# A decoder layer on eight cores: 128 MB of its weight stream in loads of 8 MB instead of 2 MB

## What was changed

With 172 pieces, of which 8 are end pieces, `near_end` is 160 and `last_large` is 144. So pieces 16 to 143 come as 16 loads of 8 pieces (8 MB, 64 KB of each row) instead of 64 loads of 2 pieces (2 MB, 16 KB of each row). A large load fills half of the ring: slots 0 to 7 or 8 to 15. For a large load the bytes on their way may be 16 MB, for all others still 4 MB. The loads of pieces 0 to 15 and from 144 on keep their sizes. The layout in memory, the ring, and all that the other engines do stay as they are; TensorE's wait for the first piece of a load now covers eight pieces.

```diff
--- before.py
+++ after.py
@@ -38,6 +38,8 @@
 
 SINGLES = 4
 
+LARGE = 8
+
 Load = namedtuple("Load", "first count")
 
 
@@ -66,8 +68,12 @@
 def loads_of(stream):
     loads, i = [], 0
     near_end = len(stream) - sum(p.kind == "e" for p in stream) - SINGLES
+    last_large = (near_end - 16) // LARGE * LARGE
     while i < len(stream):
-        count = 1 if i >= near_end else 2
+        if 2 * LARGE <= i < last_large:
+            count = LARGE
+        else:
+            count = 1 if i >= near_end else 2
         loads.append(Load(i, count))
         i += count
     return loads
@@ -126,7 +132,8 @@
 
     def landed_before(n):
 
-        return min(m for m in range(-1, n) if AT[n + 1] - AT[m + 1] <= IN_FLIGHT)
+        window = 2 * LARGE * PIECE_COLS if LOADS[n].count == LARGE else IN_FLIGHT
+        return min(m for m in range(-1, n) if AT[n + 1] - AT[m + 1] <= window)
 
     def source(n):
```

## What the kernel has to compute

```python
D_MODEL, SEQ, HEAD_DIM, N_HEADS, N_KV, D_FF = 2048, 512, 64, 32, 4, 5632   # BATCH = 1, DEPTH = 1

def swiglu_ffn(x, w_gate_up, w_down):
    g, u = jnp.split(x @ w_gate_up, 2, axis=-1)
    return (jax.nn.silu(g) * u) @ w_down

def reference(x, a_w_in, a_sinks, a_w_out, ..., ln_g, ln_b, ffn_w_gate_up, ffn_w_down):
    y = swa_sink_attention(x, a_w_in[0], a_sinks[0], a_w_out[0])
    x = layer_norm(DEEPNORM_ALPHA * x + y, ln_g[0, 0], ln_b[0, 0])
    return layer_norm(DEEPNORM_ALPHA * x + swiglu_ffn(x, ffn_w_gate_up[0], ffn_w_down[0]), ln_g[0, 1], ln_b[0, 1])
```

## Baseline

| | |
|---|---|
| time, median of 3 runs | 532.9 us (532.59 to 533.41) |
| the profiled execution | 533.88 us, span of its slowest core 532.1 us |
| spans of the eight cores | 528.7 to 532.1 us |
| granted TensorE clock, mean by core | 0.924 to 0.942 |
| TensorE busy | 394.0 us (74%) |
| DMA | 178.66 MB, mean 336 GB/s; weight queue 97.5% of 16 engines' span |
| loads of 2048 KB | 80, median 12.1 us from issue to landing |

### Profiler output for the unedited kernel

How to read it: one execution, slowest core, us unless ns; L and a number is a source line. 1 busy time by engine, 2 the same in 40 slices (tenths; PEclk the granted TensorE clock), 3 DMA queues, 4 the chain that set the end, 5 groups by cost and what they waited for, 6 DMA issues and landing times.

```text
span 532.1 us, 4188 instructions; the slowest of 8 cores (528.7 to 532.1 us)
## 1 busy us (share of the span) xinstructions
PE 394.0 (74%) x1824; PEld 146.0 (27%) x1824; DVE 35.8 (7%) x115; ACT 32.2 (6%) x81; POOL 23.8 (4%) x42
## 2 busy tenths in 40 slices
PE   5799989976788685786767677666767675686765
PEld 1343434522222331321312223212213122132221
DVE  2001223104000000000000000000000000000003
ACT  0000223300010000000000000000000000000010
POOL 6820000000000000000000000000000000000000
PEclk9999999998988989978898979899888989998999
DMA  8999999999999999999999999999999999999994
GB/s 247 331 344 342 345 347 336 344 347 344 344 339 349 342 341 352 337 346 342 344 341 347 345 342 344 336 345 347 349 340 347 340 350 329 347 341 355 340 337 145
DMA packets 13993, 178.66 MB, mean 336 GB/s; under 512 B 1556, under 2 KB 1812, under 8 KB 3096
## 3 DMA queue, kind: packets, MB, share of 16 engines
q1 hardware_dynamic: 13824, 178.32, 97.5%
q10 hardware_dynamic: 152, 0.08, 0.1%
HBM read 177.87 MB, written 0.52 MB: 335 GB/s over the span
## 4 chain that ended last, share of the span: by engine, by line
DMA 96%; PE 1%; DVE 1%; issue 0%; SPq 0%; DVEq 0%
DMA raw<-in_w_rows 96%; PE ps L605 1%; PE ps L617 0%; DVE y_row L551 0%; DVE y_row L538 0%; SPq L281 0%; PE ps L705 0%; DVEq L135 0%; SPq L271 0%; SPq L270 0%; DVE stats L483 0%; DVE meanvar L486 0%; SPq L283 0%; DVE stats L472 0%; DVE rstd L492 0%
## 5 line engine op out<-in xcount | busy, mean ns | idle before, releaser
L595 PE MATMUL ps<-raw,x1t 128*64 128x512 f32 x704 | 187.0, 680 | 80.6 <-DMA raw<-in_w_rows 79.8
L595 PEld LDWEIGHTS ps<-raw,x1t 128*64 128x64 f32 x704 | 55.6, 154 | 204.5 <-issue 116.5
L605 PE MATMUL ps<-raw,hm 128*64 128x384 f32 (+2 forms) x480 | 78.6, 470 | 31.1 <-DMA raw<-in_w_rows 31.0
L605 PEld LDWEIGHTS ps<-raw,hm 128*64 128x64 f32 x480 | 33.2, 140 | 82.0 <-issue 63.4
L605 PE MATMUL ps<-raw,o_cols 128*64 128x512 f32 x128 | 30.0, 599 | 4.1 <-DMA raw<-in_w_rows 4.1
L516 DVE TENSOR_TENSOR hm<-sg,ps 128x256 f32<-128x256 f32 x11 | 4.6, 422 | 371.0 <-ACT sg L379 371.0
L595 PE MATMUL ps<-raw,head 128*64 128x512 f32 x128 | 29.4, 598 | 0.0
L372 ACT ACTIVATE gu_rows<-ps 128x512 f32<-128x512 f32 x11 | 6.6, 597 | 327.7 <-PE ps L595 327.7
L312 POOL TENSOR_SCALAR bias<-head 64x192 f32<-64x192 f32 x32 | 21.9, 685 | 6.2 <-DMA head<-in_head 3.6
L580 PE MATMUL ps<-raw 128*128 128x512 f32 x32 | 16.6, 668 | 5.5 <-DMA raw<-in_w_rows 5.5
L605 PEld LDWEIGHTS ps<-raw,o_cols 128*64 128x64 f32 x128 | 8.9, 136 | 20.3 <-issue 16.9
(11 more groups left out here) (77 smaller groups left out, 106.1 us busy)
## 6 DMA issues: line engine op xcount, KB each, us to landing
raw<-in_w_rows SPq DMA_DIRECT2D x80, 2048.0 KB, 12.1
raw<-in_w_rows SPq DMA_DIRECT2D x4, 1024.0 KB, 10.8
raw<-in_w_rows SPq DMA_DIRECT2D x4, 512.0 KB, 11.5
raw<-in_w_rows SPq DMA_DIRECT2D x2, 768.0 KB, 12.0
raw<-in_x_halo SPq DMA_DIRECT2D x1, 1024.0 KB, 8.7
head<-in_head SPq DMA_DIRECT2D x1, 632.0 KB, 5.6
raw<-in_w_rows SPq DMA_DIRECT2D x2, 256.0 KB, 11.7
out_rows<-y_row SPq DMA_DIRECT2D x1, 256.0 KB, 2.1
```

Source lines behind the costliest of these rows:

```text
L595: step = nc.tensor.matmul(ps[half(h), bank, :], lhs(piece.part, b), slot[:, columns(2 * b + h)], start=first, stop=last)
L605: step = nc.tensor.matmul(ps[half(h), bank, 0:width], lhs, slot[:, cols], start=first, stop=last)
```

## On the chip

New time over old: 1.0256, so slower.

The kernel changed takes 546.83 us (545.09 to 548.91), the kernel before 532.95 us beside it: a ratio of 1.0256, 95% interval 1.024 to 1.0273. It is slower by 13.9 us, where 534.7 us (529.5 to 539) was forecast. The profiled execution took 548.91 us, the longest of the six; the span of its slowest core (core 5, the same as before) is 547.1 us, 15.0 us above that of before, and the eight cores lie at 536.8 to 547.1 us.

What follows compares the result with a forecast made beforehand. The weight stream (DMA) was taken to bound the kernel nearly everywhere. 532.9 + 0.8 + 2 = 535.7 us, less about 1 us for a chance that longer rows stream better, gave 534.7 us, range 529.5 to 539.

Steps and rivals of the forecast that it cites:

- the three places: Tight places for DMA: pieces 16 to 23 in attention, around the first layer norm, and the end of the large loads.
- the steady stretch: A load takes 24.3 us, its eight pieces cost TensorE about 15 us, so the queue stays full.
- The end is unchanged: Behind the last weights: TensorE catches up at the end, and the tail is unchanged.
- the three terms: Idle DMA: about 0.8 us in attention, none stated at the first layer norm, 2 us after the last large load.
- 3 us to spare: Around the first layer norm: TensorE has about 3 us to spare; no loss was added.
- The release: Attention: pieces 16 to 23 used near 106.3 us, or near 108 us with a slower clock after the long wait.
- The load in flight: Attention: it lands near 109 us, with about 0.8 us lost.
- The drain: End of large loads: first 2 MB load waits for the last large landing; queue dry once, restart and uneven engines 2 us.
- the rate: Weight stream: no row shows whether 64 KB rows beat 16 KB; nothing taken, then about 1 us off for some chance.
- its way to a faster kernel: Weight stream: 64 KB rows lift the rate by 1% over 128 MB, 3.9 us off, 531.8 us; faster 0.28.
- The two stretches cited for a DMA share of 0.99 to 1.00: Kernel before, through attention: DMA share 0.99 to 1.00 at 341 to 344 GB/s, TensorE only following.

## Review

### Why the prediction was wrong

**The main cause of the 13.9 us.** DMA runs dry three times: in the attention (near 105 us), behind the first layer norm (near 160 us) and behind the last large load (near 461 us). A load fills half of the ring, so it cannot be issued until TensorE has used the other load's eight pieces to the last; at the end the window holds the next load back until everything has landed. With this schedule and every load back at 2 MB and 16 KB rows the kernel still took 1.0208 (1.0178 to 1.0238) of the kernel before, against 1.0256 (1.024 to 1.0273) with the change: four fifths of the loss, with no large row in it. With large loads kept out of attention and layer norm the ratio was 1.0141, with the last spell alone removed (the next two loads may go while the last large one is on its way) 1.0187, with both edits 1.0061; and with 84 of TensorE's 192 matmuls on pieces 16 to 39 left out, all loads as in the change, 1.0170. In that last kernel the loads went out before the ones in flight had landed, and 100 to 200 us carried 338 and 337 GB/s in place of 313 and 299.

**What was right.** The prediction said slower, named the three places, and said that the steady stretch keeps the queue full. From 200 to 450 us the kernel changed moved 342 GB/s at a DMA share of 1.00, against 344 before. The end is unchanged, as forecast: behind the last weights TensorE took 1.98 us, before 1.95 us.

**The step that failed: the size of the three terms.** The prediction put the losses at 0.8 us in the attention, nothing around the first layer norm (3 us to spare) and 2 us at the end of the large loads. In stretches of 50 us around them the bytes fell short by 4.8, 6.3 and 6.1 us. By experiment, the first two together are worth 4.6 us (less TensorE work) to 6.4 us (no large loads there), the last 3.7 to 3.9 us, so 8.3 to 10.3 us in all where 2.8 us was forecast. The direction held and the size did not.

- *Attention.* The release was forecast for 106.3 to 108 us; it came at 108.33 us, so that part was good. The load in flight was forecast to end near 109 us; yet DMA had almost nothing left from 105 us on. It had been queued while the load before it was still under way, which landed at 84.5 us; 8 MB at 344 GB/s take 24.4 us, to 108.9 us, so some 4 us' worth of its bytes had moved by then (an estimate). Where TensorE had less to do and the next load went out at 101.92 us, the load in flight landed only near 110 us, since the bytes of two loads mix once both are queued. A load's landing with another one behind it is thus no measure of when the engines run out; the queue has to be refilled well before it.
- *Layer norm.* The 3 us to spare were eaten twice. The load with pieces 32 to 39, issued at 108.33 us into an empty queue, landed near 137.4 us, while one load's 24.3 us behind the 109 us of the forecast gives about 133 us. And TensorE was slower: pieces 32 to 35 took 8.94 us and 36 to 39 took 10.94 us, against 7.30 us and 8.78 us before, 3.8 us more together. The granted clock was 0.79 and 0.64 in these two bursts; over 150 to 200 us it was 0.71, before 0.93. The load behind it went out at 162.49 us, with DMA dry since about 159.5 us. At the durations of before it would have gone out near 158.7 us (an estimate), less than 1 us ahead of the dry spell.
- *The end of the large loads.* The drain was seen, and priced at 2 us from a store of 256 KB that landed 2.1 us after its issue. DMA moved nothing from 461 to 464 us and ran at 0.63 to 467 us. The price of a dry queue is not the latency of one small transfer but the whole stretch from where the engines thin out to where all sixteen are busy again. The Trainium skill, DMA: Bandwidth & Descriptors, section "Anatomy of one DMA — SWDGE (gpsimd) path", puts a fixed cost of about 2 us on a DMA issued from GpSimd, most of it completion; these loads are issued from SyncE, and the one spell that could be taken away alone was worth 3.7 us.

**A smaller step that failed: the rate.** The prediction took nothing for 64 KB rows, then took about 1 us off for a chance that they stream faster, and its way to a faster kernel (531.8 us) rested on that. No run shows them faster. (The two stretches cited for a DMA share of 0.99 to 1.00 both show 1.00; the 0.99 is the granted clock of one of them. No term hangs on it.) Rows of 16 KB in the same schedule took 1.0208 instead of 1.0256, and, with no dry spell, 0.9985 instead of 1.0061: 0.5 to 0.8%, 2.6 to 4.1 us. Each of these pairs was run on two different chips, and in the first the intervals almost touch, so that rows are the second cause is likely and its size is rough. An estimate from one chip alone says the same: 547.88 us with the last spell alone removed, plus the 3.9 us that removing it was worth there beside late large loads (545.42 to 541.52 us), make 551.8 us for the change, against 549.33 us in 16 KB rows, 2.5 us, with an error of about the same size. Part of the second pair is not the rate: on the slowest core with 64 KB rows TensorE took 4.86 us behind the last weights, against 1.98 us with 16 KB rows. Why longer rows should stream slower, with the engines as busy, stays open. The rule of the same page of the Trainium skill, section "Bandwidth", to batch transfers to at least 1 MiB is met by the loads in question in both kernels, with 2 MB and 8 MB; here no run shows a gain of 8 MB over 2 MB.

### What to carry to other kernels

When a load grows, the ring does not: count it in loads. With two halves the DMA has as slack only the time of one load less the slowest eight pieces of the consumer, so look at the stage with the most work between its pieces (attention, layer norm), not at the mean, and add up what a late landing and a slower clock do to the next stage. And when load sizes change along a stream, check the window at the seam: here a limit of 4 MB behind a load of 8 MB drained the queue once, for some 4 us. In these runs the engines were already busy at 0.99 to 1.00, and requests four times as large won nothing.

### What the runs showed of the hardware

TensorE's clock fell although its work was the same. With eight pieces in one go the granted clock of the slowest core over 200 to 450 us was 0.75, before 0.92; 64 matmuls in one go took 13.95 us at full clock and up to 18.86 us here. Within a burst it steps from 0.50 to 0.81 (a piece of 3 us that holds both reads 0.68) and stays there, with TensorE busy all the time (the kernel changed, core 5):

```profile
440.00:443.00 3.00, 3.00 (x10) 0.87 (x8) 0.00 (x0) 0.00 (x0) 0.00 (x0) 0.50 0.99 350
443.00:446.00 3.00, 3.00 (x12) 0.99 (x10) 0.00 (x0) 0.00 (x0) 0.00 (x0) 0.68 1.03 371
446.00:449.00 3.00, 3.00 (x14) 1.08 (x12) 0.00 (x0) 0.00 (x0) 0.00 (x0) 0.81 0.98 350
449.00:452.00 3.00, 3.00 (x14) 1.05 (x12) 0.00 (x0) 0.00 (x0) 0.00 (x0) 0.81 1.06 371
```

0.50 is the lower level, 1.2 GHz, after a wait for data. The 0.81 is neither of the two levels. The Trainium skill, TensorE: Matmul & The Clock Gate, section "Seeing it yourself", tells of a peak-current limit that takes a whole die to 13/16 of the clock when several of its cores run dense matmuls; the number agrees. The whole die does not: on the kernel changed core 1 (first line) had the full clock in a burst while core 2 of the same die (second line) had 0.81, and both held these levels, with TensorE busy, from 464 to 485 us.

```profile
464.00:467.00 3.00, 3.00 (x20) 1.11 (x18) 0.00 (x0) 0.00 (x0) 0.00 (x0) 1.00 1.01 431
```

```profile
464.00:467.00 3.00, 3.00 (x22) 1.38 (x20) 0.00 (x0) 0.00 (x0) 0.00 (x0) 0.81 1.05 355
```

Behind 467 us of the same burst core 0 stood at 1.00 and core 3 at 0.81, so the cores of a die went two and two. No run here takes that limit away, so what sets the 0.81 stays open.

The cores share what DMA reads from. From 461 to 464 us core 0 of the kernel changed was in its third dry spell (first line), and core 1, which had its own behind it (second line; it was dry from 452 to 455 us), ran far above the 344 GB/s of the steady stretch:

```profile
461.00:464.00 3.00, 2.84 (x8) 1.11 (x10) 0.00 (x0) 0.00 (x0) 0.00 (x0) 0.50 0.32 87
```

```profile
461.00:464.00 3.00, 3.00 (x24) 1.44 (x22) 0.00 (x0) 0.00 (x0) 0.00 (x0) 1.00 1.01 431
```

So a core's spell is in part another core's gain, and the eight spans spread over 10.3 us, before over 3.4 us. This may be why the slowest core is short of 17.2 us of bytes around its spells, while taking the spells away on all cores gives back about 10 us; no run separates it. The Trainium skill, HBM Reference, section "Specifications (TRN2)", says that two cores share one memory domain and that a core alone reaches about 425 GB/s against a share of about 358; the 431 and 344 GB/s here lie near these two.
